# A two-block transformer on one core: three norm sums, the place of the memory's norm, and which side the router holds still

### What is the reference?

```python
def _rmsnorm(x, g):
    xf = x.astype(jnp.float32)
    y = xf * lax.rsqrt(jnp.mean(xf * xf, axis=-1, keepdims=True) + RMS_EPS)
    return (y * g.astype(jnp.float32)).astype(x.dtype)

# first_block
h = _rmsnorm(x, g_mix[l])                          # 512 tokens: "norm_x"
rq, rk, rv, rg, nq, nk, nv, xq, gate_logits = jnp.split(h @ w_in[l], split_points, axis=-1)
y_xa = _memory_cross_attention(xq, _rmsnorm(mem, g_mem[l]), w_mem_kv[l]) @ w_xa_o[l]   # 256 rows: "norm_mem"
...
x = x + _hierarchical_moe(_rmsnorm(x, g_ffn[l]), w_router_group[l], ...)
return _rmsnorm(x, g_final)                        # "norm_first"; the next block begins with a norm of this: ("attn_pre", 0)

def _hierarchical_moe(h, w_rg, b_rg, w_re, b_re, w_gate, w_up, w_down):
    b, s, d = h.shape
    t = h.reshape(b * s, d)
    g_n, e_n = MOE_GROUPS, MOE_EXPERTS_PER_GROUP
    grp_p = jax.nn.softmax((t @ w_rg + b_rg).astype(jnp.float32), axis=-1)
    grp_w, grp_idx = lax.top_k(grp_p, 1)
    exp_logits = (t @ w_re + b_re).astype(jnp.float32).reshape(-1, g_n, e_n)
    in_grp = jnp.take_along_axis(exp_logits, grp_idx[:, :, None], axis=1)[:, 0]
    top_w, top_idx = lax.top_k(jax.nn.softmax(in_grp, axis=-1), MOE_TOP_K)
    top_w = top_w / jnp.sum(top_w, axis=-1, keepdims=True) * grp_w
    exp_w = jnp.sum(jax.nn.one_hot(top_idx, e_n, dtype=jnp.float32) * top_w[..., None], axis=1)
    combine = (jax.nn.one_hot(grp_idx[:, 0], g_n, dtype=jnp.float32)[:, :, None] * exp_w[:, None, :]).astype(t.dtype)
    out = jnp.zeros_like(t)
    ...
```

### What does the change do?

- norm_x and norm_mem use the helpers that later norms use (below): VectorE adds the squares of tiles 0 to 6, and TensorE sums that tile and tile 7. norm_mem's squares, adds and sums move into the stage of ret_v0, and its root, reciprocal and scaling into ret_v1. ret_v1 uses banks 4 to 7, so that several waits between stages fall away.
- norm_first's eight squares are added by VectorE (`fused "squares of two norms"`), and TensorE makes one product with ones.
- The router's weights (20 columns) are the side that TensorE holds, and 512 tokens stream past: logits come out as 20 x 512, ScalarE copies them, and four transposes turn them back, after the first of eight groups of transposes of `h`.
- "Places" are 5 products over up to 80 columns (a running sum with zeros behind it) in the place of 14 over 16 columns; three VectorE operations that give the units' experts (on which the loads of the experts' weights wait) go behind those of the units' rows.

```diff
@@ -313,11 +313,12 @@
                         ("ee", 4), ("e2", 4), ("o1", 4), ("o2", 4)):
             R[name] = route[:, at:at + 4 * w].rearrange("p (t n) -> p t n", t=4)
             at += 4 * w
-        for name, w in (("gm", 4), ("best", 4), ("gw", 4), ("em", 4), ("n", 16), ("units", 16), ("from", 16), ("to", 16),
+        for name, w in (("gm", 4), ("best", 4), ("gw", 4), ("em", 4), ("units", 16), ("from", 16), ("to", 16),
                         ("rank_of", 8), ("from_of", 8), ("steps_of", 8), ("place", 8), ("unit", 8), ("slot", 8),
-                        ("weight", 8), ("ue", UNITS), ("w", UNITS), ("both", 64)):
+                        ("weight", 8), ("ue", UNITS), ("w", UNITS), ("both", 64), ("n", 16)):
             R[name] = route[:, at:at + w]
             at += w
+        both_and_none = spread(R["both"], (1, 80))
         R["sel"] = route[:, at:at + 64].rearrange("p (t g e) -> p t g e", t=4, g=4)
         assert at + 64 <= 640
 
@@ -1420,10 +1421,11 @@
 
         def run_values(e, which, tag):
             n, lhs, nb, dst = value_stages[tag]
+            g0 = 4 if tag == "ret_v1" else 0
             if which == "pe":
-                values_pe(e, tag, n, lhs, nb)
+                values_pe(e, tag, n, lhs, nb, g0)
             else:
-                values_move(e, which, tag, n, dst, nb * P)
+                values_move(e, which, tag, n, dst, nb * P, g0)
 
 
 
@@ -1994,18 +1996,22 @@
                 stage("pe", pe, wait)
 
             pe.wait_ge(unit_loaded, 16)
-            norm_pe(pe, "norm_x", job_of["norm_x"])
+            post_sums(pe, "norm_x", job_of["norm_x"])
             begin(wait=False)
             run_plain(pe, "pe", "ret_qk", after_norm(pe, "norm_x"))
-            pe.wait_ge(*moved_at("ret_qk", 0))
+            begin(wait=False)
+            for g in (2, 3):
+                pe.wait_ge(*moved_at("ret_qk", g))
+            run_values(pe, "pe", "ret_v0")
+            begin(wait=False)
             pe.wait_ge(inputs_loaded, 16 * 6)
-            norm_pe(pe, "norm_mem", job_of["norm_mem"])
-            begin()
-            pe.wait_ge(*small.at("lambda products"))
-            pe.matmul(ps[:, 7, 0:2 * LAYERS], ones[0:32, :], cols[0:32, 40:40 + 2 * LAYERS], start=True, stop=True)\
+            for g in range(2):
+                pe.wait_ge(*moved_at("ret_v0", g))
+            post_sums(pe, "norm_mem", job_of["norm_mem"])
+            pe.matmul(ps[:, 1, 0:2 * LAYERS], ones[0:32, :], cols[0:32, 40:40 + 2 * LAYERS], start=True, stop=True)\
                 .then_inc(*multiplied.on("lambda"))
-            run_values(pe, "pe", "ret_v0")
-            begin()
+            for g in (6, 7):
+                pe.wait_ge(*moved_at("ret_qk", g))
             run_values(pe, "pe", "ret_v1")
             begin()
             rope_pe(pe, "rope1", rope1)
@@ -2071,17 +2077,19 @@
             begin(wait=False)
 
             ready = after_norm(pe, "norm_moe")
-            for t in range(4):
-                for k in range(KT):
-                    if t == 0:
-                        ready(k, 0)
-                    mm = pe.matmul(ps[:, 0, t * 20:(t + 1) * 20], h[:, k, t * P:(t + 1) * P], w_router[:, k, :],
-                                   start=(k == 0), stop=(k == KT - 1))
-            mm.then_inc(*multiplied.on("logits"))
+            for k in range(KT):
+                ready(k, 0)
+                mm = pe.matmul(ps[0:20, 3, :], w_router[:, k, :], h[:, k, 0:SEQ], start=(k == 0), stop=(k == KT - 1))
+            mm.then_inc(*multiplied.on("turned logits"))
 
             for t in range(4):
                 for half in range(2):
                     g = 2 * t + half
+                    if g == 1:
+                        pe.wait_ge(*act_moved.at("turned logits"))
+                        for q in range(4):
+                            mm = pe.transpose(ps[:, 0, q * 20:(q + 1) * 20], tmp[0:20, 6, q * P:(q + 1) * P], ident[0:20, 0:20])
+                        mm.then_inc(*multiplied.on("logits"))
                     bank = 4 + g % 4
                     if g >= 4:
                         pe.wait_ge(*act_moved.at("h_tok", g - 4))
@@ -2090,12 +2098,9 @@
                     mm.then_inc(*turned.on("h_tok", g))
 
             pe.wait_ge(*small.at("choices"))
-            for t in range(4):
-                for t2 in range(t + 1):
-                    pe.matmul(ps[:, 1, t * 16:t * 16 + 16], ones if t2 < t else cc("before"),
-                              R["both"][:, t2 * 16:t2 * 16 + 16], start=(t2 == 0), stop=(t2 == t))
-            for t in range(4):
-                mm = pe.matmul(ps[:, 1, 64:80], ones, R["both"][:, t * 16:t * 16 + 16], start=(t == 0), stop=(t == 3))
+            pe.matmul(ps[:, 1, 0:80], cc("before"), both_and_none, start=True, stop=False)
+            for t in range(1, 5):
+                mm = pe.matmul(ps[:, 1, t * 16:80], ones, R["both"][:, 0:80 - t * 16], start=False, stop=(t == 4))
             mm.then_inc(*multiplied.on("places"))
 
             pe.wait_ge(*small.at("units with weights"))
@@ -2191,9 +2196,8 @@
                 mm = pe.matmul(ps[:, 0, :], spread(cols[:, 52 + k:53 + k], (0, P)), tmp[:, k, :], start=(k == 0),
                                stop=(k == KT - 1))
             mm.then_inc(*summed.on(tag, 0))
-            for k in range(KT):
-                mm = pe.matmul(ps[:, 4, :], ones, tmp[:, k, :], start=(k == 0), stop=(k == KT - 1))
-            mm.then_inc(*summed.on("norm_first"))
+            pe.wait_ge(*fused.at("squares of two norms", KT - 1))
+            pe.matmul(ps[:, 4, :], ones, rstd[:, 1, :], start=True, stop=True).then_inc(*summed.on("norm_first"))
             begin(wait=False)
             for l in range(LAYERS):
                 own = BOTH if l < LAYERS - 1 else SEQ_ONLY
@@ -2243,7 +2247,10 @@
                 return x_loaded[k // 2], 16
 
             act.wait_ge(*small.at("epsilons"))
-            norm_act(act, "norm_x", job_of["norm_x"], x_tile)
+            for k in range(KT):
+                act.wait_ge(*x_tile(0, k))
+                post_square(act, "norm_x", 0, k, SEQ, xs(k, 0, SEQ))
+            roots(act, "norm_x", job_of["norm_x"], 0)
             begin(wait=False)
             act.wait_ge(params_loaded, 16)
 
@@ -2253,13 +2260,15 @@
             act.wait_ge(*small.at("one plus"))
             nc.scalar.activation(route[:, 24:32], route[:, 16:24], ACT.Ln).then_inc(*exped.on("decay log"))
             run_plain(act, 0, "ret_qk")
+            begin(wait=False)
             act.wait_ge(inputs_loaded, 16 * 6)
-            norm_act(act, "norm_mem", job_of["norm_mem"])
-            begin()
+            for k in range(KT):
+                post_square(act, "norm_mem", 0, k, CTX, xs(k, SEQ, CTX))
+            run_values(act, 0, "ret_v0")
+            begin(wait=False)
+            roots(act, "norm_mem", job_of["norm_mem"], 0)
             act.wait_ge(*multiplied.at("lambda"))
-            nc.scalar.activation(cols[:, 44:48], ps[:, 7, 0:2 * LAYERS], ACT.Exp).then_inc(*exped.on("lambda"))
-            run_values(act, 0, "ret_v0")
-            begin()
+            nc.scalar.activation(cols[:, 44:48], ps[:, 1, 0:2 * LAYERS], ACT.Exp).then_inc(*exped.on("lambda"))
             run_values(act, 0, "ret_v1")
             begin()
             begin()
@@ -2309,6 +2318,8 @@
             begin(wait=False)
             roots(act, "norm_moe", job_of["norm_moe"], 0)
             begin(wait=False)
+            act.wait_ge(*multiplied.at("turned logits"))
+            nc.scalar.activation(tmp[0:20, 6, :], ps[0:20, 3, :], ACT.Copy).then_inc(*act_moved.on("turned logits"))
             act.wait_ge(*small.at("group distance"))
             nc.scalar.activation(R["ge"], R["gd"], ACT.Exp).then_inc(*exped.on("groups"))
             act.wait_ge(*small.at("expert distance"))
@@ -2441,6 +2452,8 @@
             nc.vector.memset(cols[:, 0:1], 1e-6).then_inc(*small.on("epsilon norm"))
             nc.vector.memset(cols[:, 60:61], 1e-12).then_inc(*small.on("epsilon of two norms"))
             nc.vector.memset(cols[:, 1:2], 1e-5).then_inc(*small.on("epsilons"))
+            for k in range(1, KT - 1):
+                post_add(dve, "norm_x", 0, k, SEQ)
             dve.wait_ge(params_loaded, 16)
             norm_dve(dve, "norm_x", job_of["norm_x"])
             begin(wait=False)
@@ -2467,8 +2480,12 @@
             then(nc.vector.tensor_tensor(route[:, 56:64], t_, d_, ALU.subtract), "lg", 8)
             lg = route[:, 56:64]
             run_plain(dve, 1, "ret_qk")
+            begin(wait=False)
+            for k in range(1, KT - 1):
+                post_add(dve, "norm_mem", 0, k, CTX)
+            run_values(dve, 1, "ret_v0")
+            begin(wait=False)
             norm_dve(dve, "norm_mem", job_of["norm_mem"])
-            begin()
             dve.wait_ge(*exped.at("lambda"))
             for l in range(LAYERS):
                 own_lam = cols[:, 48 + l:49 + l]
@@ -2477,8 +2494,6 @@
```

(20 more changed lines are left out.)

### What did one profiled run look like?

How to read it: one execution, slowest core, us unless ns; L and a number is a source line. 1 busy time by engine, 2 the same in 40 slices (tenths; PEclk the granted TensorE clock), 3 DMA queues, 4 the chain that set the end, 5 groups by cost and what they waited for, 6 DMA issues and landing times. The chain is left out here.

```text
span 3650.7 us, 33525 instructions
## 1 busy us (share of the span) xinstructions
PE 3383.9 (93%) x12414; PEld 2117.5 (58%) x12414; DVE 1362.9 (37%) x1961; ACT 888.3 (24%) x1558; POOL 660.9 (18%) x406
## 2 busy tenths in 40 slices
PE   7899999999899999899999789999989999789997
PEld 3344454444444444455665568888874666458886
DVE  2246348283201010407567561111142556741113
ACT  2020031110101010203356442222221245532222
POOL 0100020000000000101224222222210023334442
PEclk9999999999799999899999899999999999899999
DMA  4114315351688888411111001111111101112221
GB/s 156 57 46 184 138 35 200 123 197 70 228 321 329 320 324 317 150 46 35 22 29 46 35 35 58 69 68 58 59 45 70 42 16 38 34 65 96 92 92 58
DMA packets 68407, 402.15 MB, mean 110 GB/s; under 512 B 8736, under 2 KB 10144, under 8 KB 26320
## 3 DMA queue, kind: packets, MB, share of 16 engines
q1 hardware_dynamic: 58752, 364.16, 28.3%
q0 software_dynamic: 9552, 36.64, 2.7%
HBM read 369.04 MB, written 16.25 MB: 106 GB/s over the span
## 5 line engine op out<-in xcount | busy, mean ns | idle before, releaser
L1643 PE MATMUL ps<-arena_round 128*128 128x512 f32 (+1 forms) x1584 | 540.9, 354 | 0.0
L1968 POOL TENSOR_TENSOR arena_round<-ring,arena_round 128x1024 fp32r<-128x1024 f32 x148 | 357.2, 2414 | 743.7 <-ACT arena_round L1782 743.7
L646 PE MATMUL ps<-h,ring 128*128 128x512 f32 (+1 forms) x1152 | 429.2, 535 | 4.3 <-DVE mods L805 3.2
L1642 PE MATMUL ps<-h_round,arena_round 128*128 128x512 f32 (+1 forms) x1056 | 378.5, 358 | 13.5 <-DVE arena_round L580 13.3
L2116 PE MATMUL ps<-ring,arena 128*128 128x512 f32 x736 | 331.5, 600 | 13.6 <-DMA ring<-in_stream 11.2
L646 PEld LDWEIGHTS ps<-h,ring 128*128 128x128 f32 x1152 | 219.8, 191 | 213.9 <-issue 205.2
L1644 PE MATMUL ps<-h_round,arena_round 128*128 128x512 f32 (+1 forms) x1056 | 335.2, 359 | 0.0
L1643 PEld LDWEIGHTS ps<-arena_round 128*128 128x128 f32 x1584 | 298.3, 188 | 44.4
L1642 PE MATMUL ps<-arena_round 128*128 128x512 f32 x720 | 258.7, 359 | 21.8 <-DVE h L519 18.3
L1197 PE MATMUL ps<-work,arena 128*128 128x512 f32 (+1 forms) x560 | 269.7, 569 | 5.3 <-ACT work L1250 5.1
L1183 PE MATMUL ps<-arena_round 128*128 128x512 f32 (+2 forms) x504 | 245.7, 561 | 6.3 <-ACT arena_round L1225 6.3
(11 more groups left out here) (295 smaller groups left out, 4169.0 us busy)
## 6 DMA issues: line engine op xcount, KB each, us to landing
ring<-in_stream SPq DMA_DIRECT2D x324, 1024.0 KB, 4.8
y_rows<-arena POOLq DMA_DIRECT2D x23, 512.0 KB, 7.9
arena<-arena SPq DMA_DIRECT2D x72, 96.0 KB, 2.2
arena<-arena SPq DMA_DIRECT2D x24, 192.0 KB, 3.0
x<-in_xT SPq DMA_DIRECT2D x4, 512.0 KB, 6.5
h_rows<-arena POOLq DMA_DIRECT2D x4, 512.0 KB, 3.6
arena<-in_trig POOLq DMA_DIRECT2D x2, 1024.0 KB, 5.7
arena<-arena SPq DMA_DIRECT2D x16, 128.0 KB, 2.4
```

Of the source, the lines that this page charges most:

```text
L646: mm = pe.matmul(ps[:, banks[pi], 0:cn], w, rhs(k, c0, cn), start=(k == 0), stop=(k == K - 1))
L1642: pe.matmul(ps[:, banks[pi], 0:cn], wh, high[:, c0:c0 + cn], start=start, stop=False)
L1643: pe.matmul(ps[:, banks[pi], 0:cn], wh, low[:, c0:c0 + cn], start=False, stop=False)
L1968: nc.gpsimd.tensor_tensor(w_low[:, s, :], ring[:, c % RING, a:a + HALF * P], w_high[:, s, :].bitcast(F32), ALU.subtract).then_inc(low_spli ...
```

### What were the times without the change?

| | |
|---|---|
| measured, 3 runs | median 3657.96 us (3648.83 to 3658.90) |
| profiled execution: its own time | 3652.61 us |
| profiled execution: span | 3650.7 us |
| mean granted TensorE clock | 0.962 |
| TensorE matmuls | 3383.9 us busy, 93% of the span, 12414 instructions |
| TensorE weight loads | 2117.5 us, 58% |
| VectorE | 1362.9 us, 37% |
| ScalarE | 888.3 us, 24% |
| GpSimd | 660.9 us, 18% |

### What happened to the run time?

The edit hardly moved the run time (-0.41%).

Six runs of each kernel on one chip: 3641.05 us median after the change (3637.78 to 3644.05) against 3656.68 us before (3648.83 to 3659.78). The ratio is 0.9959, with a 95% interval of 0.9946 to 0.9972: 15.6 us, or 0.4%, faster. The profiled execution took 3644.05 us (span 3641.8), the slowest of its six, and that of before 3652.61, faster than five of the six beside it; the two spans differ by only 8.9 us.

A forecast was written before the change was run, and what follows sets the result against it. TensorE was taken to set the pace, its gaps priced by stage: memory's norm 12.5, norm_x 2.3, router 7.7 and norm_first 1.0 sum to 23.5 us saved, so 3634 us, range 3624 to 3644.

The forecast's parts named there:

- norm_first: Norm before the next projection: root comes 5 us earlier, projection 2.7 us; colder TensorE gives back much, leaving 1.0 us.
- its largest term: Memory's norm, between queries/keys and values: the 10.2 us gap and most of the slow clock behind it go, together 12.5 us.
- The first norm's sums on VectorE: norm_x at program start: adds keep one step behind the squares, sum near 15.3 instead of 17.6 us, gaining 2.3 us.
- The router's logits: Router: 16 matmuls of 512 columns take 9.2 us instead of 15.4; copy and turning back add 1.3, leaving 5.0 us.
- Its places: Router: VectorE's wait of 2.67 us for the places nearly goes, gaining 2.2 us.
- The units' experts moved behind: Router: asking for experts' weights later takes 1.3 us off the rows' chain, but two transfers collide, leaving 0.5 us.
- The strongest danger named: Across the kernel: a busier TensorE is granted less; one more 91 us slice at clock 0.7 costs over 20 us.

### Why the prediction came true as a whole, and where three of its terms were wrong

Forecast were 3634 us, within 3624 to 3644, by a sum of 23.5 us; measured were 3641.05 against 3656.68 us, 15.6 us less (ratio 0.9959, 0.9946 to 0.9972). The direction and the range held; the sum was too large by 8 us, and the measured time lies only 3 us inside the upper end of the range. What saved the forecast is that its largest term was right; three of the others were not.

**The main cause: memory's norm no longer stops TensorE.** This norm stood between the projection of the queries and keys and that of the values, and TensorE waited for its root and scaling. Moving it into the values was forecast at 12.5 us, of which 10.2 were the gap between two projections and the rest the slow clock behind it. That was right. From the first copy of queries and keys to the first copy of the values it was 67.63 us and is 54.93: 12.70 us less. TensorE's granted clock over the first 9.4 us of the values was 0.74 and is 1.00. With this part of the change alone the kernel took 3642.46 us against 3657.22 (ratio 0.9953, 0.9940 to 0.9967), 14.8 us less. The new sums and the lambda product stand where the next values had waited for their weights: from the first copy of the values to the first rotation behind them it was 51.79 us and is 52.00.

**The first norm's sums on VectorE: the step failed.** Forecast were 2.3 us: with the adds one step behind the squares, the sum was to end near 15.3 us in the place of 17.6. Measured were 0.1: the root is 9.79 us behind the first square in the place of 9.88, and the same code differs by 0.4 from trace to trace (9.43 to 9.79 with the change, 9.44 to 9.89 without). The adds did keep up, and the matmuls began at 13.65 us. But a sum that ends at 15.3 us lets the four matmuls run at the pace of a TensorE that is at work, and they are now its first: each takes about 1 us. With products that nobody reads added so that TensorE was busy until 0.5 us before, the four took 2.02 us in the place of 3.79 and the root came 7.93 us behind the first square. So at full clock the term would have been 1.9 us, and the slow clock took 1.8 of it.

**The router's logits: right. Its places: the way right, the size too large.** Holding the 20 columns of weights still while 512 tokens stream past was forecast at 5.0 us (4.9 by its own terms, 15.4 - 9.2 - 1.3), the shorter sum that gives the places at 2.2 (VectorE's wait of 2.67 us was to go nearly whole; 1.00 of it stayed). Measured are 20.54 - 15.30 = 5.2 and 10.07 - 8.40 = 1.7; against another trace with the places of before, 9.33 us, the second is only 0.9. The logits' product took 15.40 us as 64 matmuls of 20 columns and takes 9.08 as 16 of 512, where 9.2 were forecast. Part of this is the clock's: the granted clock was 0.50 over the whole of the narrow product and came back to 1.00 about 4 us into the wide one. How much, no run tells apart. The Trainium skill ("TensorEngine Tiling (Array Packing)", section "Instruction Overhead") gives every matmul a fixed cost of some 60 cycles, so that one column takes as long as 60. The trace agrees in direction: a matmul of 20 columns took 0.24 us, one of 512 columns 0.57 us.

**The units' experts moved behind: the sign was wrong.** Three small VectorE operations, on which the loads of the experts' weights wait, were moved behind those that find the token rows. Forecast were 0.5 us won: 1.3 from the shorter chain, less 0.8 for the collision of two transfers. The chain did shorten by 1.35 us (11.54 to 10.19), but the gather of the first rows took 9.01 us in the place of 4.68. The experts' weights are asked for by those operations; they had been on the way 8.34 us when the gather began, and now 2.44, so that the gather runs with DMA engines 90% busy where they were 50% busy. With the three operations alone put back, the gather took 4.78 us and the first expert's gate came 3.1 us earlier, counted from the router norm's root (52.49 against 55.58 us). So by its stage this part of the change costs 3 us, which the times can't show (that kernel's ratio is 0.9953, 0.9936 to 0.9970, beside 0.9959): the collision had been seen and was priced at a fifth of its size. The Trainium skill says that a DMA engine takes turns between the queues that have work for it ("DMA: Bandwidth & Descriptors", section "Queues, rings and completion order"), which fits a small gather on one queue that is held up by three large loads on another; no run here shows the turns themselves.

**norm_first: the step failed.** In the norm at the end of the first block VectorE now adds the squares, and TensorE makes one product in the place of eight. Forecast was 1.0 us, as 2.7 won less what a colder TensorE gives back. The first half held: from the stage's first root to the projection's first matmul it was 8.31 us and is 5.76 (6.63 in one trace of three, where VectorE's adds still held up the reciprocal). But TensorE then idles 3.8 to 4.6 us in the place of 1.5, and the projection starts at a clock of 0.50 that lasts about 6 us, where it had been 1.00: from its first matmul to its second tile it was 14.0 us and is 16.7 to 17.0. So 1.7 to 2.55 us are won and 2.7 to 3.0 lost: the colder TensorE gives back all of the gain, where the forecast had kept 1.0 of it. With that sum put back alone, the kernel took 3637.39 us against 3653.77, ratio 0.9958 beside 0.9959: no gain that the times can show. With products that nobody reads in the new gap both halves were good at once, 5.76 and 14.01 us.

That TensorE falls to 1.2 GHz (0.50) when it idles and comes back to 2.4 GHz (1.00) when it has been busy is also told in the Trainium skill ("TensorE: Matmul & The Clock Gate", section "What's actually happening"). The trace agrees: both levels are seen in the kernel after, 1.00 before the idle stretch of 3.77 us ahead of the projection and 0.50 behind it.

By stages the sum is now 12.7 - 0.2 for memory's norm and the values, 0.1 for the first norm, 5.2 + 1.7 + 1.35 - 4.3 = 3.9 for the router, and between -0.1 and -1.3 for norm_first: 15.2 to 16.4 us, against 15.6 measured. One stretch stays outside this sum. From the first rows' transpose to the first expert's gate it took 12.9 to 13.0 us in three kernels (that of before, and those with memory's norm or the router's part alone) and 11.4 to 11.7 in five: the kernel after, and the four made from it by putting one piece back or by adding products. From 6.8 to 8.8 us behind that transpose the granted clock was 0.51 in the kernel before and 1.00 in the one after; why it came back earlier stays open.

The strongest danger named, a lower granted clock over a long slice because TensorE is busier, did not show: the mean clock was 0.962 and is 0.964. One reading behind it was wrong: the profile of before shows a clock of 0.7 in one of its 40 slices, not in two, and that of after in none. What one pair of traces can't tell is the rest of the kernel: the stretch from the rotation to the router's root, untouched, took 742.3 to 749.3 us in eight traces, and the experts' stage between its first gate and the first summed rows 530.5 to 541.1 us.

### What carries over to other kernels?

A norm whose inputs are there early can stand inside a projection that does not need it, with its sums behind and its scaling in the next: here the gap of 10.2 us went, and so did the slow clock behind it. Taking matmuls off TensorE where it waits anyway wins little, and can lose: count the idle time that they leave, and price what follows it at half clock. Before an operation is moved off a chain, look for what it triggers: here three small operations of 1.3 us sent 3 MB of loads into the way of the gather that the chain was for.

### What did the runs show of the hardware?

- At a granted clock of 1.00 the fp32 matmuls of 512 columns come 0.43 us apart (27.63 us for 64), and at the start of the program, after an idle TensorE, about 0.95 us apart (3.79 us for four).
- The clock was down after 3.2, 3.8, 4.1 and 4.6 us of idle TensorE, and was not after 1.5 us (in the kernel before, with norm_first's sum put back, and with products that nobody reads in the gap). At the projection's start it cost 2.7 to 3.0 us.
- In the profile of the kernel after, the granted clock reads 1.00 from the start of the program (the row below), while the first matmuls, at 13.65 us, take about 1 us each. In the kernel with 24 added products the column reads 0.50 over the same sums, and they take as long. So near the start of a program the durations tell the clock, and the column may not.

```profile
14.00:15.00 1.00, 1.00 (x2) 0.46 (x2) 0.00 (x0) 0.00 (x0) 0.00 (x0) 1.00 1.01 426
```

- Of products that nobody reads, 24 that ended 3.24 us before the first norm's sums did not speed them (3.52 us); 37 that ended 0.5 us before them did (2.02 us).
- A gather of 128 rows took 4.7 to 4.9 us while the DMA engines were 48 to 51% busy, and 9.0 to 9.4 us while they were 86 to 90% busy.
- In the router, 64 matmuls of 20 columns ran for 15.4 us with the granted clock at 0.50 to their end; under the 16 of 512 columns in their place it was back near 1.00 after about 4 us.
